# A decoder layer on eight cores: the first tile's weight units are cast into the ring and stored from there

## The diff under test

The first tile's sixteen units (q to wo1) are cast straight into ring slots (`cl`) by GpSimd once the slot is free, and SyncE stores each from its slot to the scratch (`st`), from which the later tiles load them. Only up and dn are still cast from DRAM to the scratch (`cs`), at other places of GpSimd's order. In tile 0 the row blocks 2 and 3 are loaded into `xh[1]` (the second residual buffer) at the start, and `xh[1]` gets the residual rows of tile 1 once those are transposed. ScalarE's convolution copy of a tile waits for one event more (`P_dn ... "yt"`).

```diff
@@ -226,8 +226,8 @@
 for _n in UNIT_LEN:
     UNIT_AT[_n] = 128 * sum(UNIT_LEN[_m] for _m in UNIT_AT)
 NWTS = 128 * sum(UNIT_LEN.values())
-FIRST = ["q", "kvg", "dq", "dk"]
-CASTS = ["dv", "z"] + [f"ma{i}" for i in range(4)] + FIRST + [f"md{i}" for i in range(4)] + ["wo0", "wo1"] + [f"up{i}" for i in range(NPAIR // 2)] + [f"dn{i}{j}" for i in range(4) for j in range(2)]
+FIRST = ["q", "kvg", "dq", "dk", "dv", "z"] + [f"ma{i}" for i in range(4)] + [f"md{i}" for i in range(4)] + ["wo0", "wo1"]
+CASTS = [f"up{i}" for i in range(NPAIR // 2)] + [f"dn{i}{j}" for i in range(4) for j in range(2)]
 
 
 def _pack_weights(w_in, w_a, w_d, w_o, w_up, w_dn):
@@ -262,7 +262,7 @@
 def _sched():
     s = [("e8",), ("ada", 0), ("ada", 1), ("wc",)]
     s += [x for l in _x_chain(0) for x in l]
-    s += [("adal", 2), ("adal", 3), ("bias",)] + [("cs", n) for n in CASTS] + [("xl", t, b) for t in range(2) for b in range(NB)]
+    s += [("adal", 2), ("adal", 3), ("bias",)] + [("cl", n) for n in FIRST] + [("st", n) for n in FIRST] + [("cs", n) for n in CASTS] + [("xl", t, b) for t in range(2) for b in range(NB)]
     s += _proj(0)
     for t in range(NTILES + 1):
 
@@ -418,10 +418,10 @@
 var.p2.3=310.27424 y.p2.3=313.302693
     """,
     "POOL": """
-cs.dv=-530.00 cs.z=-529.50 cs.ma0=-529.00 cs.ma1=-528.50 cs.ma2=-528.00 cs.ma3=-527.50 cs.q=-250.00 cs.kvg=-247.00 cs.dq=-244.00 cs.dk=-241.00
-cs.md0=-220.00 cs.md1=-215.00 cs.md2=-210.00 cs.md3=-205.00 cs.wo0=-200.00 cs.wo1=-195.00 cs.up0=-180.48 cs.up1=-172.48 cs.up2=-164.48 cs.up3=-156.48
-cs.up4=-148.48 cs.up5=-140.48 cs.up6=-132.48 cs.up7=-124.48 cs.up8=-116.48 cs.up9=-108.48 cs.up10=-100.48 cs.dn00=-92.48 cs.dn01=-84.48 cs.dn10=-76.48
-cs.dn11=-68.48 cs.dn20=-60.48 cs.dn21=-52.48 cs.dn30=-44.48 cs.dn31=-36.48 adal.2=-300 adal.3=-299 adal.4=-161.2 adal.5=-161.1
+cl.q=-530 cl.kvg=-529 cl.dq=-528 cl.dk=-527 cl.dv=-262 cl.z=-255 cl.ma0=-180 cl.ma1=-175 cl.ma2=-170 cl.ma3=0
+cl.md0=36 cl.md1=36.5 cl.md2=49 cl.md3=52 cl.wo0=60 cl.wo1=64 cs.up0=-230 cs.up1=-218 cs.up2=-206 cs.up3=-194
+cs.up4=-182 cs.up5=-170 cs.up6=-158 cs.up7=-146 cs.up8=-134 cs.up9=-122 cs.up10=-110 cs.dn00=-98 cs.dn01=-86 cs.dn10=-74
+cs.dn11=-62 cs.dn20=-50 cs.dn21=-38 cs.dn30=-26 cs.dn31=-14 adal.2=-300 adal.3=-299 adal.4=-161.2 adal.5=-161.1
 cd=-523.049409 xA.0=-388.736719 xA.1=-351.010973 xA.2=-308.164558 xA.3=-297.719055 cvS.0=-254.305683 cvS.1=-243.436619 cvS.2=-234.440513
 cvS.3=-193.238493 cvS.4=-188.59463 cvS.5=-186.748358 cvS.6=-173.709133 cvS.7=-173.588062 ss=-168.555132 dn.0.0.0=-154.206854 dn.0.2.0=-153.936862
 dn.0.1.0=-152.826773 dn.1.0.0=-152.542334 dn.1.2.0=-150.025276 dn.0.3.0=-149.057031 dn.1.1.0=-148.229708 dn.1.3.0=-142.479012 dn.0.1.1=-134.900715
@@ -438,6 +438,9 @@
 up.15.1=216.089194 hi.14=216.821773 up.16.1=217.709774 hi.15=220.831096 hi.16=224.335683 up.17.1=229.903975 hi.17=232.933661 up.18.1=237.218396
 hi.18=238.721947 up.19.1=241.648108 hi.19=241.676396 up.20.1=242.946575 hi.20=244.912208 up.21.1=248.480331 hi.21=249.765488 pr.p2.0=295.436104
 pr.p2.1=301.934612 po.p2.0=309.075184 pr.p2.2=311.256053 po.p2.1=323.366444 pr.p2.3=325.597689 po.p2.2=339.593446 po.p2.3=343.404821
+    """,
+    "SP": """
+st.q=-315 st.kvg=-309 st.dq=-303 st.dk=-297 st.dv=-250 st.z=-243 st.ma0=-168 st.ma1=-163 st.ma2=-158 st.ma3=12 st.md0=48 st.md1=48.5 st.md2=61 st.md3=64 st.wo0=72 st.wo1=76
     """,
 }
 
@@ -493,7 +496,7 @@
         return PLACES["PE"][k]
     if k == "ada":
         return PLACES["PE"][f"ada.{f[1]}"]
-    if k in ("adal", "cs"):
+    if k in ("adal", "cs", "cl", "st"):
         return at[f"{k}.{f[1]}"]
     if k == "zh":
         return f[1] * PERIOD + at["cd"] - 0.05
@@ -534,17 +537,17 @@
     "PE": "ada e8 bias gw xT pnT q k v cvP cvN z at dn ma md wo up dw y2",
     "ACT": "ada e8 gw xA xB xT pnA pnB pnT q k v g cvP cvS z at es dn ma md pw p2 up ge dw",
     "DVE": "ada e8 bias wc gw xA xB xT pnA pnB pnT v g cvP cvN ss at den dn ma md var y up dw",
-    "POOL": "adal cs zh zd cd zf cf xA pnA cvS ss hal dn md pr po up hi",
-    "SP": "xn xl out",
+    "POOL": "adal cs cl zh zd cd zf cf xA pnA cvS ss hal dn md pr po up hi",
+    "SP": "xn xl out st",
 }
 
 
 def _runs(eng, f):
     if eng == "SP":
-        return f[0] in ("xn", "xl", "out") or bool(_units_of(f))
+        return f[0] in ("xn", "xl", "out", "st") or bool(_units_of(f))
     if f[0] not in KINDS[eng].split():
         return False
-    return f[0] in ("ada", "adal", "e8", "cs", "bias", "wc", "gw", "zh", "zd", "zf") or _key(f)[0] in PLACES[eng]
+    return f[0] in ("ada", "adal", "e8", "cs", "cl", "bias", "wc", "gw", "zh", "zd", "zf") or _key(f)[0] in PLACES[eng]
 
 
 def _units_of(st):
@@ -578,7 +581,8 @@
         if _u not in UNIT_NO:
             UNIT_NO[_u] = len(UNITS)
             UNITS.append(_u)
-assert sorted(n for t, n in UNITS[:NSLOT]) == sorted(FIRST)
+FRESH = [t == 0 and n in FIRST for t, n in UNITS]
+LANDING = [sum(FRESH[v] == FRESH[u] for v in range(u % NSLOT, u + 1, NSLOT)) for u in range(len(UNITS))]
 
 
 def _banks():
@@ -768,18 +772,13 @@
         d_xn = [sem(f"d_xn{i}") for i in range(2)]
         d_o = [sem(f"d_o{b}") for b in range(NB)]
         d_w = [sem(f"d_w{i}") for i in range(NSLOT)]
-        cast_of = {"q": "qk", "kvg": "qk", "dq": "dqk", "dk": "dqk", "dv": "dvz", "z": "dvz", "wo0": "wo", "wo1": "wo"}
-        for n in UNIT_LEN:
-            if n[:2] in ("ma", "md"):
-                cast_of[n] = n[:2] + str(int(n[2]) // 2)
-            if n[:2] == "dn":
-                cast_of[n] = n[:3]
-            if n[:2] == "up":
-                cast_of[n] = "up" + str(int(n[2:]) // 2)
-        cast_n = {c: 16 * sum(cast_of[n] == c for n in UNIT_LEN) for c in set(cast_of.values())}
+        cast_of = {n: n[:3] if n[:2] == "dn" else "up" + str(int(n[2:]) // 2) for n in CASTS}
+        cast_n = {c: 16 * sum(cast_of[n] == c for n in CASTS) for c in set(cast_of.values())}
         d_cast = {c: sem("d_c_" + c) for c in sorted(cast_n)}
         d_ada = [sem(f"d_ada{i}") for i in range(4)]
         d_f = [sem(f"d_f{i}") for i in range(NSLOT)]
+        d_st = [sem(f"d_st{i}") for i in range(NSLOT)]
+        d_xq = [sem(f"d_xq{i}") for i in range(2)]
 
         V_set = sig("v_set", "mk", "raug", "esb", "ident", "ones", "nsink", "nea", "cactb", "wc", "b0", "b1", "b2", "b3")
         A_set = sig("a_set", "nea", "cact")
@@ -859,7 +858,26 @@
 
         def unit_in(t, n):
             u = UNIT_NO[t, n]
-            return (d_f[u], 16) if u < NSLOT else (d_w[u % NSLOT], 16 * (u // NSLOT))
+            return (d_f if FRESH[u] else d_w)[u % NSLOT], 16 * LANDING[u]
+
+        def stored(u):
+            return d_st[u % NSLOT], 16 * LANDING[u]
+
+        def slot_free(w, u):
+            if u >= NSLOT:
+                if UNITS[u - NSLOT][1] == "kvg":
+                    w.wait_ge(*P_k.at("k", UNITS[u - NSLOT][0]))
+                w.wait_ge(*unit_done(u - NSLOT))
+                if FRESH[u - NSLOT]:
+                    w.wait_ge(*stored(u - NSLOT))
+
+        def xrows(t, b):
+            return xh[1][:, b, :] if t == 0 and b >= 2 else xnb[b % 2][:, :]
+
+        def xrows_in(t, b):
+            if t == 0:
+                return (d_xq if b >= 2 else d_xn)[b % 2], 16
+            return d_xn[b % 2], 16 * (2 * t + b // 2)
 
         def slot(t, n):
             return wring[UNIT_NO[t, n] % NSLOT]
@@ -941,7 +959,7 @@
                 w.wait_ge(*V_xb.at("x", n))
                 for kc in (2 * k2, 2 * k2 + 1):
                     for b in range(2):
-                        i = pe.transpose(out=p[:, (kc % 2) * 256 + b * 128:(kc % 2) * 256 + b * 128 + 128], in_=xnb[b][:, kc * 128:(kc + 1) * 128], identity=ident)
+                        i = pe.transpose(out=p[:, (kc % 2) * 256 + b * 128:(kc % 2) * 256 + b * 128 + 128], in_=xrows(t, 2 * hf + b)[:, kc * 128:(kc + 1) * 128], identity=ident)
                 i.then_inc(*P_xt.up("t"))
 
             def pnT(t, kc):
@@ -1257,18 +1275,18 @@
                 fn(out=(g2w if which else g1w)[:, :], in_=ps2(BANK["gw", which, s]), func=AF.Copy).then_inc(*A_gw.up("w"))
 
             def xA(t, b):
-                w.wait_ge(d_xn[b % 2], 16 * (2 * t + b // 2 + 1))
+                w.wait_ge(*xrows_in(t, b))
                 k = SQ_NO["xA", t, b]
                 if k:
                     w.wait_ge(*A_sq.at("q", k - 1))
                 if t:
                     w.wait_ge(*V_xv.at("v", 4 * (t - 1) + b))
-                fn(out=jk, in_=xnb[b % 2][:, :], func=AF.Square, accum_out=pn_ss[:, NB + b:NB + b + 1]).then_inc(*A_sq.up("q"))
+                fn(out=jk, in_=xrows(t, b), func=AF.Square, accum_out=pn_ss[:, NB + b:NB + b + 1]).then_inc(*A_sq.up("q"))
 
             def xB(t, b):
                 if b % 2 == 0:
                     w.wait_ge(*G_xr.at("r", 4 * t + b))
-                    fn(out=xnb[0][:, :], in_=xnb[0][:, :], func=AF.Copy, scale=pn_r[:, NB + b:NB + b + 1]).then_inc(*A_xb.up("x"))
```

(47 more changed lines are left out.)

## The computation

```python
mod = silu(c) @ ada_w + ada_b
sh1, sc1, g1, sh2, sc2, g2 = split(mod, 6)
u = rms_norm(x, norm_mix_pre) * (1 + sc1) + sh1
proj = u @ w_in                      # attention q,k,v | DeltaNet q,k,v | z | beta, a | gate_a | gate_d
y_attn = sliding_window_gqa(...)     # 8 query heads, 2 kv heads, window 128, sinks, relative bias
y_dn = gated_deltanet(...)           # causal conv 4, l2 norm, chunked delta rule, gated rms norm
y = (sigmoid(gate_a) * (y_attn @ w_attn_branch) + sigmoid(gate_d) * (y_dn @ w_dn_branch)) @ w_out
h = x + g1 * rms_norm(y, norm_mix_post)
u = rms_norm(h, norm_ffn_pre) * (1 + sc2) + sh2
v = causal_depthwise_conv(u @ ffn_w_up, ffn_conv_w)      # width 3, 2 x 2816 channels
gate, val = split(v, 2)
out = h + g2 * rms_norm((gelu(gate) * val) @ ffn_w_down, norm_ffn_post)
```

## The kernel as it stood

| | us |
|---|---|
| three timed runs | 2,549.96, 2,620.27, 2,664.81 (median 2,620.27) |
| profiled execution, its own time | 2,546.97 |
| span in the profile, slowest core (fastest core) | 2,545.4 (2,538.7) |

### Its profile

The page is one execution under the profiler, slowest core; times in us unless marked ns, Lnnn a source line. Parts: engine busy times, 40 slices in busy tenths (PEclk is TensorE's granted clock), DMA queues, the critical chain, the costliest instruction groups (busy, mean ns, idle before and its releaser), DMA issues.

```text
span 2545.4 us, 48143 instructions; the slowest of 8 cores (2538.7 to 2545.4 us)
## 1 busy us (share of the span) xinstructions
PE 2258.3 (89%) x14394; PEld 1235.6 (49%) x14394; DVE 1553.5 (61%) x3070; ACT 1419.3 (56%) x3166; POOL 1241.5 (49%) x1202
## 2 busy tenths in 40 slices
PE   3665499999989999999989998999989998999797
PEld 1334244555455554555455554555455554555343
DVE  1444346785568656785568566775678566764371
ACT  1442236773477546774477547763577547753461
POOL 2145214673257524673267435672267435673372
PEclk7875699899989999899989999999989998999899
DMA  9999999924613344324613344234613353234232
GB/s 170 157 175 111 171 166 191 184 96 145 209 67 143 122 151 159 112 102 154 207 65 139 112 171 160 100 117 133 210 64 132 126 183 134 100 109 151 98 134 90
DMA packets 81079, 351.27 MB, mean 138 GB/s; under 512 B 7187, under 2 KB 12476, under 8 KB 62780
## 3 DMA queue, kind: packets, MB, share of 16 engines
q1 hardware_dynamic: 55436, 300.44, 34.8%
q0 software_dynamic: 25392, 47.75, 15.4%
HBM read 379.11 MB, written 48.26 MB: 168 GB/s over the span
## 4 chain that ended last, share of the span: by engine, by line
PE 66%; DVE 13%; issue 8%; ACT 5%; DMA 4%; POOL 3%; another core or an unknown queue 0%; DVEq 0%; ACTq 0%; POOLq 0%; SPq 0%
PE ps L962 32%; PE ps L1220 11%; PE ps L1196 4%; DVE rN L1638 3%; PE ps L1169 2%; PE ps L1183 2%; PE ps L1104 2%; DMA rH<-ada_w 2%; PE ps L1114 2%; PE ps L1118 2%; PE ps L952 1%; DVE rF L1813 1%; DVE rF L1808 1%; PE ps L944 1%; PE ps L1080 1%
## 5 line engine op out<-in xcount | busy, mean ns | idle before, releaser
L962 PE MATMUL ps<-uT,wr 128*128 128x512 bf16 x4928 | 1126.5, 380 | 16.9 <-DVE rF L1813 11.4
L962 PEld LDWEIGHTS ps<-uT,wr 128*128 128x128 bf16 x4928 | 470.3, 98 | 541.7 <-issue 32.6
L1220 PE MATMUL ps<-rH,wr 128*128 128x512 bf16 x1408 | 319.1, 379 | 1.0 <-POOL rH L2016 1.0
L2024 POOL TENSOR_TENSOR rF<-rF 128x511 f32<-128x511 f32 x176 | 223.3, 1269 | 123.7 <-DVE rF L1816 89.1
L1638 DVE SCALAR_TENSOR_TENSOR rN<-ps,vec,rN 128x509 f32<-128x509 f32 (+2 forms) x288 | 213.8, 747 | 70.7 <-ACT hdn L1351 50.1
L2016 POOL TENSOR_TENSOR rH<-rF 128x512 bf16<-128x512 f32 x176 | 223.7, 1271 | 32.4 <-ACT rF L1488 25.8
L1220 PEld LDWEIGHTS ps<-rH,wr 128*128 128x128 bf16 x1408 | 135.2, 98 | 148.3 <-issue 2.2
L1419 ACT ACTIVATE rN<-ps 128x512 bf16<-128x512 f32 x160 | 93.8, 601 | 199.6 <-PE ps L1114 194.1
L2003 POOL TENSOR_TENSOR por<-por,half 128x1 f32<-128x1 f32 x64 | 35.1, 549 | 308.3 <-DVE por L1791 308.0
L1747 DVE TENSOR_TENSOR rN<-ps,mk 128x512 bf16<-128x512 f32 x192 | 127.7, 685 | 84.6 <-PE ps L1104 83.8
L2010 POOL TENSOR_TENSOR xh<-xh,rH 128x1024 f32<-128x1024 f32 x64 | 150.6, 2359 | 29.7 <-DVE rH L1800 29.7
(11 more groups left out here) (225 smaller groups left out, 4026.8 us busy)
## 6 DMA issues: line engine op xcount, KB each, us to landing
wr<-wsc_up SPq DMA_DIRECT2D x88, 1024.0 KB, 4.9
wr<-wsc_dn SPq DMA_DIRECT2D x64, 704.0 KB, 4.3
wr<-wsc_ma SPq DMA_DIRECT2D x32, 768.0 KB, 4.5
wr<-wsc_md SPq DMA_DIRECT2D x32, 768.0 KB, 6.6
xnb<-x SPq DMA_DIRECT2D x32, 512.0 KB, 6.5
xh<-x SPq DMA_DIRECT2D x32, 512.0 KB, 9.0
wr<-wsc_wo SPq DMA_DIRECT2D x16, 1024.0 KB, 6.1
out<-xh SPq DMA_DIRECT2D x32, 512.0 KB, 5.1
```

The costliest lines, as they stand in the source:

```text
L962: i = mm(out=p, lhsT=wu[:, kc, c0:c0 + 128], rhs=uT[t % 2][:, kc, :], start=kc == 0, stop=kc == KC - 1)
L1220: i = mm(out=p, lhsT=wd[:, f, (oc % 2) * 128:(oc % 2) * 128 + 128], rhs=hidT[:, fc, :], start=fc == 0, stop=fc == NPAIR - 1)
L2024: tt(out=acc, in0=acc, in1=fft[pr % 2][:, 1:T], op=ALU.add).then_inc(*G_up.up("v"))
```

## A guess before measuring

In the first 500 us, transfer engines were taken to bound supply and a chain of short dependent steps the arithmetic. 36 us back, less 12 and 6, took 18 off the undisturbed 2,547 us: 2,529 us, range 2,490 to 2,575.

## Measured

The edit cost 1.6% of the run time.

| | before | after |
|---|---|---|
| timed runs, median us | 2,585.11 (2,548.24 to 2,664.81, 4 runs) | 2,588.67 (2,586.82 to 2,592.81, 4 runs) |
| ratio of the undisturbed runs | | 1.0161, 95% interval 1.0149 to 1.0174 |
| profiled execution, its own time | 2,546.97 | 2,588.25 |
| span of the slowest core (fastest core) | 2,545.4 (2,538.7) | 2,586.7 (2,572.1) |

The kernel became slower by 1.6%, about 41 us.

What follows compares the result with a forecast made beforehand.

Steps and rivals of the forecast that it cites:

- the casts of ma3, md and wo: First tile: these casts now come at 325 us and later, behind what is left of up and dn; some 6 us more.
- the new order: Casting queue: casts no longer stand in one long backlog ahead of what is needed soon; expected to be the larger effect.
- Less work on the queue: Casting queue: q, kvg, dq and dk cast once and not twice, 3.7 MB less, 30 us of its transfer time.
- The adaLN weights 4 and 5: Last adaLN weights, late behind the casts: most of 4.7 and 3.6 us back, 12 us with two shorter gaps.
- The rows of x at the start: Start: the 12.6 us wait for the second row pair goes, its load no longer waiting for the first pair's transposes.
- The late casts of dv and z: Tile 0: behind a free slot and two adaLN loads, landing near 116 us, not 110; eats most of the 12.6 us.
- Tile 1's rows: Wait for tile 1's rows: about 5 of its 11.3 us come back.
- The 7 us at tile 1's dv and at wo: Waits of 14.6 and 12.7 us at dv and wo: perhaps 7 us come back.
- The way to the slower side: In-order queues hold up work; md and wo late by 6 us on each of six units would give 2,565 us.
- The store queue: It works in order, so a store waiting for a cast holds up work behind it; part of the slower side.

## Looking back

### Why the prediction was wrong

The forecast was 2,529 us, 18 us faster; measured were 2,588.67 us, 41 us slower, outside the range of 2,490 to 2,575.

**Main cause.** All casts (transfers that turn the float32 weights into bfloat16) share GpSimd's one transfer queue, and the change put the cast of ma3, the last unit of the ma matmuls, at 289.5 us, behind the casts of up and dn, which nothing wants until the feed-forward (from about 500 us). It landed 76.7 us later, and TensorE, which works through its list in order, needed 58.6 us and not 26.4 from the first to the last ma matmul. With ma3's cast put behind ma2's and the dn casts behind wo1's, and all else as in the change, the kernel took 2,554.95 us: 34 of the 41 us. With the same issue time and only the eight dn casts (5.8 MB) taken from ahead of it, ma3 landed after 27.7 us, so it is what stands ahead and not the late issue that cost the time. The Trainium skill, "DMA: Bandwidth & Descriptors", section "SWDGE vs HWDGE vs iDMA", says that a cast during a transfer is to be had from GpSimd only; the trace agrees in that every cast here ran on GpSimd's queue, so none passed the backlog on another.

**The step that failed: the casts of ma3, md and wo "behind what is left of up and dn: some 6 us more".** This term measured 32.2 us at ma3, 7.6 at md and 7.7 up to and with wo, 47.5 us in all. Only ma3 stood behind the backlog: md0's cast, issued at 394 us, landed after 8.9 us, so what md and wo cost is something else (see Open). The prediction had the rate, 8.2 us per MB, and did not multiply it by what stood in line: 7.3 MB ahead of ma3's cast, 60 us by that rate, while TensorE wanted ma3 some 50 us after the issue (it began to wait at 339 us). It had the place wrong too: it put ma3 at 325 us or later, and the cast went out at 289.5 us, with more of the backlog still ahead. Before the change ma stood near the front of the queue and dn at its end. The change dropped 3.6 MB and put up and dn ahead of ma3, md and wo, and the prediction called the new order the larger gain.

**Less work on the queue was no gain by itself.** The duplicate casts went (3.7 MB forecast, 3.6 measured), and the engines were busy 63 us less for casts in the first 500 us. It did not outweigh the order, as the free time lay elsewhere: on the slowest core the DMA share fell to 0.76 at 100 to 150 us and to 0.60 at 350 to 400 us, and was 1.0 in between, ma3's time in line included.

**What was right.** The adaLN weights 4 and 5: 12 us forecast, 12.4 us came (27.2 to 14.8 us for that stretch). dv was forecast near 116 us and landed at 115.2.

**What was half right.** The rows of x at the start: of 12.6 us, TensorE's first q matmul gained 7.1. The late casts of dv and z were priced at "most of the 12.6" (12 us in the sum) and cost 14.6; z, forecast near 116 us like dv, landed at 127.1, and TensorE waited 11.7 us for dv and 5.5 for z. So tile 0's DeltaNet rounds began 7.5 us later than before and not at the same time. The reason given, two adaLN loads ahead of them on the queue, holds: with these moved behind dv and z, dv landed in 10.7 us and not 24.3, and the rounds began 14.6 us sooner. Tile 1's rows gave 2.4 us at most, not 5. The 7 us at tile 1's dv and at wo did not come: the stretches they lie in, md and up to wo, got longer by 7.6 and 4.8 us.

**The way to the slower side.** The prediction named the right kind of event, md and wo late by 6 us on each of six units, which gave 2,565 us; its 6% was for a loss over 2%, and the measured 1.6% lies between 2,565 us (0.7%) and that. md and wo cost less than these 36 us: 15.3 in the change, and 14 with the backlog taken away. What it missed was one unit, ma3, late by 32 us. The store queue, also named there, was not the main cause: with ma3's store behind the loads that it held, the loads went out 43 us earlier and cores 4 to 7 took 2,580.6 us against 2,579.0, with ma3 itself landing after 85.1 us and not 76.7. It does matter as soon as anything else improves: with only adaLN loads 2 and 3 moved behind dv and z, and the stores of ma0 to ma2 still waiting ahead of tile 1's rows, the 14.6 us won at the head were lost again up to adaLN 4 (130.8 us for that stretch and not 111.2). With ma3's cast early, the dn casts last, those two loads behind dv and z and the stores of ma0 to ma2 behind tile 1's first rows, the kernel took 2,537.25 us, 0.9959 of before (0.9944 to 0.9975): the idea was worth having, its order was not. No run tells apart what the loads and what the stores gave in that kernel.

**Open.** Whether the 14 us left at md and wo come from the landing of a cast, from GpSimd's own list or from the lower clock behind each wait was not tried apart. The chain has md2's cast issued right after a piece of GpSimd's work (line 2022), which points at the list as well; that was read, not shown.

### What to carry to other kernels

When transfers are moved between queues, write down for each one when it is issued, how many MB stand ahead of it on its own queue, and when its reader wants it; here MB ahead times the queue's own rate gives 60 of the 76.7 us that ma3's cast took, and the smaller sum over the queue told nothing about it. On this kernel it paid to sort the queue by the time of use, and not to let a store that waits for a landing stand ahead of a load that is wanted. When one such limit is removed, look for the next that is fixed in time (here the rows of tile 1, then md0) before judging what a head start is worth.

### What the runs showed of the hardware

One and the same form of transfer, a 768 KB cast from DRAM into SBUF, landed after 8.9, 16.8, 27.7, 29.1 and 76.7 us, by what was in its queue. 5.8 MB less ahead made it 49 us shorter, 8.4 us per MB. SyncE's queue went on beside that line: with the loads moved ahead of ma3's store, tile 1's q (1 MB) was asked for at 323.21 us, while ma3's cast, issued at 287.7 us, still stood in line, and landed after 12.7 us; the cast took 85.1 us. In the first 500 us after the change SyncE's 512 KB loads of x into `xh` landed in 20.8 us (median) and the dn casts of 704 KB in 84.5 us. The Trainium skill, "DMA: Bandwidth & Descriptors", section "Queues, rings and completion order", says that each DMA engine takes turns, packet by packet, between the queue rows that have work. By that rule a backlog hurts its own queue far more than another; the trace agrees, with 12.7 against 85.1 us. The other queue is not free of cost either: those loads made ma3's cast land 8.4 us later than without them (85.1 against 76.7 us).

TensorE's granted clock fell in a wait (core 5 after the change): it was 1.00 ahead of the 27.6 us without work, 0.50 right behind it, 0.53 behind a second wait of 3.7 us (374 to 381 us), and 1.00 again at 381 to 390 us.
